# The feed-forward stage of a hybrid layer: split weights taken out, fp32 blocks made stationary, nine weight slots in place of five

## The chip, the cores and the metric

The kernel runs on all 8 cores of one Trainium2 chip, four cores to a die. Each core computes 64 of the 512 tokens of the output (its own window), and does so alone: the cores exchange nothing. The metric is the device time of the slowest core, in microseconds (us).

## The reference

One layer of width 1024 over 512 tokens. Four mixers (a gated delta net, a block attention, a latent attention, a state-space model) read one projection of the normed input, and their outputs go through `w_out`. The feed-forward network (FFN) behind them is what the change touches:

```python
x = x + jnp.concatenate([o_a, o_b, o_c, o_d], axis=-1) @ w_out
h = rmsnorm(x, norm2_g)
gate, val = jnp.split(causal_dwconv(h @ ffn_w_up, ffn_conv_w), 2, axis=-1)   # 1024 -> 2 * 2816, 3 taps over tokens
x = x + (jax.nn.silu(gate) * val) @ ffn_w_down                               # 2816 -> 1024
return rmsnorm(x, final_norm_g)
```

Everything is fp32. The FFN's weights are 1024 x 5632 and 2816 x 1024 numbers, 34.6 MB, and each core reads all of them.

## The kernel before

Each engine has one instruction stream, written by hand; semaphores tie them together. The mixers' part follows one list of steps, which the change leaves as it is. The FFN comes behind it.

**Weights.** They stand in HBM as units of 128 x 4096 fp32 (2.1 MB). SyncE (SP) issues a transfer for each unit in order (`sync`, L616 to L629): it waits until the unit's slot in SBUF is free (L617) and then issues one transfer, or two where the slot is in two pieces. A wait of SP holds up every unit behind it. Units 0 to 7 are the mixers' weights and `w_out`; units 8 to 18 are the 11 *up* units, each with the 256 gate and 256 value columns of one group `g`; units 19 to 24 are the *down* weights, four 128 x 1024 blocks `j` to a unit, and two in the last (22 blocks in all). The FFN uses five slots in turn: `rot`+`s5w` (buffers of the state-space part), `ring` 2, `ring` 0, the frame buffer `hT`, and `ring` 1.

**Split weights.** A quarter of a unit (128 x 1024) is a *quantum* `q`. ScalarE copies each quantum to `w_hi`, rounded to fp32r (`high`, L1298). VectorE or GpSimd then computes the rest, `w_lo = w - w_hi` (`lows`, L1689, and L1888); in the up part they take turns, in the down part GpSimd has every fourth. Both have five places, and `w_hi` of a quantum waits until the matmuls on the one five before are done (`w_used`). The activations are split in the same way, `h_hi` and `h_lo`. A quantum's raw slot comes free when `w_lo` is there.

**Up.** The 66 token columns (64 own and 2 before them) are stationary, and 512 weight columns move: per group 8 contraction blocks x 3 products (hi*hi, lo*hi, hi*lo). The result has tokens on the partitions. So ScalarE copies it to `upsb` (L1343, with the norm's factor per token), TensorE transposes it back in four pieces (L1003), and then come the three taps (ScalarE L1327, VectorE L1713), silu (L1332), the product `g_sb` (L1720) and its two parts in `g_parts` (L1722, L1723), which are written with both parts side by side.

**Down.** `g_parts` of block `j`, 128 columns wide (64 tokens, high and low), is stationary; `w_hi` and `w_lo` move in halves of 512. The two token halves of the result are added at the end (L1358, L1742), then comes the last norm and the store.

VectorE's stream in the FFN is: `lows`, taps of group g-1, `lows`, product and parts of group g-1.

Of the kernel before, what the change touches and what calls it, by code (L numbers as in the profile page):

```python
# [16 lines left out]
F32 = mybir.dt.float32  # L17
F32R = mybir.dt.float32r
# [6 lines left out]
RING = 3  # L25
SPLIT = 5
P = 128
# [75 lines left out]
TAIL = 3  # L103
WARM = 3
QUANTA = DPU * UPG + JF
# [117 lines left out]
def hybrid_core(nc, a):  # L223

    ctx = ExitStack()
    with ctx:
# [25 lines left out]
        gk = [sb(f"gk{p}", [P, L]) for p in range(PAIRS)]  # L252
        gv = [sb(f"gv{p}", [P, L]) for p in range(PAIRS)]
# [35 lines left out]
        stat = sb("stat", [WIN, 5])  # L289

        with ExitStack() as mixing:
            gdn = [mixing.enter_context(nc.sbuf_tensor(f"gdn{p}", [P, GDN], F32)) for p in range(PAIRS)]
            s5buf = mixing.enter_context(nc.sbuf_tensor("s5buf", [P, S5T + 4 * ST * WIN], F32))

        w_hi = sb("w_hi", [P, SPLIT, D], F32R)
        w_lo = sb("w_lo", [P, SPLIT, D], F32R)
        h2_hi = sb("h2_hi", [P, KD, WIN], F32R)
        h2_lo = sb("h2_lo", [P, KD, WIN], F32R)
        g_parts = sb("g_parts", [P, JF, 2, OWN], F32R)
        conv = [sb(f"conv{b}", [P, 4, OWN]) for b in range(2)]  # L300
        upsb = [sb(f"upsb{b}", [WIN, L]) for b in range(2)]
        g_sb = sb("g_sb", [P, 2, OWN])
# [7 lines left out]
        for p in range(PAIRS):  # L310
# [16 lines left out]
            s["state"] = gv[p][:].rearrange("p (c v) -> p c v", c=NCH)  # L327
# [26 lines left out]
        x3 = mok[0:OWN].rearrange("p a t -> p (a t)")  # L354
        junk = mov[0:WIN].rearrange("p b n -> p (b n)")
        gain = [gv[hf][0:OWN, :] for hf in range(2)]
        y_sb = [gk[hf][0:OWN, :] for hf in range(2)]
# [3 lines left out]
        S_FRAME, S_S5 = RING, RING + 1  # L361
        FFN_SLOTS = [S_S5, U_LATE % RING, U_OUT0 % RING, S_FRAME, (U_OUT0 + 1) % RING]
# [3 lines left out]
        def bank(b, n=L, at=0):  # L366
# [13 lines left out]
        slot_loaded = [sem(f"weights_loaded{s}") for s in range(RING + 2)]  # L380
# [42 lines left out]
        up_copied, up_t, up_tap, up_conv, up_silu, g_ready, first_half, x3_low, x3_ready, x3_sq, y_ready, up_mid, w_used = (  # L423
            sem(n) for n in ("up_copied", "up_transposed", "up_first_tap", "up_conv_done", "up_silu", "g_ready", "first_half",
                             "x3_low", "x3_ready", "x3_squares", "out_ready", "up_second_tap", "split_weights_used"))
        hi_ready = [sem(f"high_parts{s}") for s in range(SPLIT)]
        lo_ready = [sem(f"low_parts{s}") for s in range(SPLIT)]
# [54 lines left out]
        def quantum(q):  # L482

            u = U_UP0 + q // DPU
            pieces = slots[slot_of[u]]
            piece, at = divmod(q % DPU, DPU // len(pieces))
            return u, pieces[piece][:, D * at:D * at + D]

        def split(ready, q):

            return ready[q % SPLIT], q // SPLIT + 1
# [70 lines left out]
        for u in range(U_UP0, UNITS):  # L562
            q = DPU * (u - U_UP0)
# [9 lines left out]
        pool_lows = [q for q in range(QUANTA) if (q % 2 == 0 if q < DPU * UPG else q % 4 == 2)]  # L573
        dve_lows = [q for q in range(QUANTA) if q not in pool_lows]
# [28 lines left out]
        def _(sp):  # L603
# [10 lines left out]
            for u in range(1, UNITS):  # L614
# [14 lines left out]
                if u == U_UP0 + len(FFN_SLOTS):  # L629

                    for hf in range(2):
                        sp.dma_start(gain[hf], a["gain"][:, L * hf:L * hf + L].broadcast_to([OWN, L])).then_inc(s_gain, 16)
            for hf in range(2):
                sp.wait_ge(y_ready, hf + 1)
                sp.dma_start(a["out"][:, L * hf:L * hf + L], y_sb[hf]).then_inc(s_store, 16)
# [4 lines left out]
        def _(pe):  # L640
# [356 lines left out]
            def transposed(g):  # L997

                pe.wait_ge(up_copied, g + 1)
                if g >= 2:  # L1000
                    pe.wait_ge(up_conv, 4 * (g - 1))
                for m in range(4):
                    ins = pe.transpose(bank(6 + g % 2, WIN, WIN * m), upsb[g % 2][:, P * m:P * m + P],  # L1003
                                       ident[0:WIN, 0:WIN])
                ins.then_inc(up_t, 1)


            for g in range(UPG):
                out = bank(4 + g % 2)[0:WIN]
                if g >= 2:  # L1010
                    pe.wait_ge(up_copied, g - 1)
                for i in range(DPU):
                    q = DPU * g + i
                    pe.wait_ge(*split(lo_ready, q))
                    for k in (2 * i, 2 * i + 1):
                        if g == 0 and k % 4 == 0:
                            pe.wait_ge(h2_act, k // 4 + 1)
                        cols = slice(L * (k % 2), L * (k % 2) + L)
                        mm(out, h2_hi[:, k], w_hi[:, q % SPLIT, cols], k == 0, False)
                        mm(out, h2_hi[:, k], w_lo[:, q % SPLIT, cols], False, False)  # L1020
                        if g == 0 and k % 4 == 0:
                            pe.wait_ge(h2_dve, k // 4 + 1)
                        ins = mm(out, h2_lo[:, k], w_hi[:, q % SPLIT, cols], False, k == KD - 1)
                    ins.then_inc(w_used, 1)
                    if g and i == 1:
                        transposed(g - 1)

            for hf in range(2):  # L1030
                mm(bank(hf), C("ident", P, hi=WIN, off=HALO), x2[:, L * hf:L * hf + L], True, False)
            def down(j, hf):
                s = (DPU * UPG + j) % SPLIT
                for n, w in enumerate((w_hi, w_lo)):
                    ins = mm(bank(hf), g_parts[:, j].rearrange("p a t -> p (a t)"), w[:, s, L * hf:L * hf + L],
                             False, n == 1 and j == JF - 1)
                return ins

            for j in range(JF):
                if j == 2:  # L1040
                    transposed(UPG - 1)
                pe.wait_ge(*split(lo_ready, DPU * UPG + j))
                pe.wait_ge(g_ready, j // 2 + 1)
                ins = down(j, 0)
                if j < JF - TAIL:
                    down(j, 1).then_inc(w_used, 1)

            ins.then_inc(first_half, 1)
            for j in range(JF - TAIL, JF):
                down(j, 1).then_inc(w_used, 1)  # L1050
# [3 lines left out]
        def _(act):  # L1054
# [20 lines left out]
            for step, arg in ORDER:  # L1075
# [25 lines left out]
                elif step == "evac":  # L1101
# [7 lines left out]
                    if name == "k0":  # L1109
                        act.wait_ge(*used(name))  # L1110
                        act.activation(gk[0][:], k0_raw, ACT.Copy, scale=V("conv", 6 * 3 + 2)).then_inc(conv0, 1)
                    elif name in ("v0", "k1", "v1"):
                        p, j = int(name[1]), "qkv".index(name[0])
                        act.activation((gk if j == 1 else gv)[p][:], bank(b), ACT.Copy,
# [63 lines left out]
                elif step == "silu":  # L1178
# [7 lines left out]
                    t = gq[:].rearrange("p a t -> p (a t)") if name == "q" else (gk if name[0] == "k" else gv)[int(name[1])][:]  # L1186
# [19 lines left out]
                elif step == "gnorm":  # L1206
# [5 lines left out]
                    act.activation(t, gk[p][:], ACT.Square).then_inc(pre_act[p], 1)  # L1212
# [3 lines left out]
                elif step == "gates":  # L1216
# [7 lines left out]
                    kk = gk[p][:].rearrange("p (c i) -> p c i", c=NCH)  # L1224
# [686 lines left out]
```

## Time and profile before

| | |
|---|---|
| time, median of 3 runs | 413.51 us (413.3 to 414.12) |
| span of the profiled execution, slowest core (4) | 409.9 us |
| what the median has beyond that span | 3.6 us |
| spans of the 8 cores | 402.9 to 409.9 us |
| busy: TensorE, VectorE, ScalarE, GpSimd | 358.1, 246.9, 182.3, 130.2 us |
| moved by DMA | 56.6 MB per core |

How to read it: PE is TensorE's matmuls, PEld its weight loads, DVE VectorE, ACT ScalarE, POOL GpSimd, SP the engine that issues the transfers. Start times count from the first instruction of the span. TensorE's matmuls overlap one another, so the time from the start of one to the start of the next, its *pitch*, is what a row of many costs, not the mean duration of one. All plain matmuls have one line (L642), that of a helper.

### The profile page before, as it was taken

What the parts mean: (1) busy time and instruction counts of PE and PEld (TensorE: products, weight loads), DVE (VectorE), ACT (ScalarE), POOL (GpSimd) and SP (SyncE); (2) the same over time, 40 slices, a digit from 0 to 9 for tenths busy, and PEclk for the clock granted to TensorE, in tenths of its full rate; (3) what the DMA queues carried; (4) which work ended last, traced back from release to release, by engine and by line L of the source; (5) the groups of instructions that cost most, each with busy time, mean ns of one, the idle gap of its engine ahead of it and who ended that gap; (6) DMA issues with size and microseconds to landing.
All of it is one profiled execution on the core that took longest, in us unless ns stands there. A gap on an engine that the chain in (4) does not pass through costs nothing.

```text
span 409.9 us, 5099 instructions; the slowest of 8 cores (402.9 to 409.9 us)
## 1 busy us (share of the span) xinstructions
PE 358.1 (87%) x1900; PEld 250.7 (61%) x1900; DVE 246.9 (60%) x416; ACT 182.3 (44%) x331; POOL 130.2 (32%) x148
## 2 busy tenths in 40 slices
PE   5999894989999999999998999969968778786872
PEld 1446342868999968799986756625534444444642
DVE  3975696423521146212078433274999999999992
ACT  3326543253112020232266622358855666656762
POOL 9101995011100000015044000083944466632430
PEclk9899996886999999999999999988998989898888
DMA  8996505000000320032050830599976556664001
GB/s 191 327 284 215 204 3 205 2 0 0 2 2 0 101 106 2 0 90 118 2 205 0 305 134 0 204 310 316 317 290 230 205 215 235 257 254 167 2 0 26
DMA packets 6613, 56.61 MB, mean 138 GB/s; under 512 B 891, under 2 KB 891, under 8 KB 2877
## 3 DMA queue, kind: packets, MB, share of 16 engines
q1 hardware_dynamic: 6589, 56.30, 39.9%
q8 instruction: 15, 0.25, 0.3%
q14 instruction: 9, 0.07, 0.1%
HBM read 56.03 MB, written 0.26 MB: 137 GB/s over the span
## 4 chain that ended last, share of the span: by engine, by line
PE 51%; DVE 34%; issue 7%; ACT 5%; POOL 1%; DMA 1%; DVEq 0%; SPq 0%; POOLq 0%; ACTq 0%
PE ps L642 47%; DVE w_lo L1689 10%; DVE g_parts L1722 5%; DVE g_parts L1723 4%; DVE conv L1713 4%; PE ps L741 3%; DVE g_sb L1720 1%; DMA hT<-frame 1%; DVE hT L1422 1%; ACT w_hi L1298 1%; DVE q L1501 1%; PE ps L707 1%; DVE s5buf L1646 1%; ACT s5buf L1096 1%; DVE gv L1384 1%
## 5 line engine op out<-in xcount | busy, mean ns | idle before, releaser
L642 PE MATMUL ps<-hT,ring 128*128 128x512 f32 (+3 forms) x288 | 76.9, 421 | 4.8 <-DVE hT L1422 3.6
L642 PEld LDWEIGHTS ps<-hT,ring 128*128 128x128 f32 (+1 forms) x288 | 41.4, 189 | 33.9 <-issue 32.2
L642 PEld LDWEIGHTS ps<-gdn 128*128 128x128 f32 x448 | 55.6, 197 | 5.7 <-DVE gv L1591 2.7
L642 PE MATMUL ps<-gdn 128*128 128x64 f32 (+1 forms) x448 | 56.8, 278 | 1.3 <-DVE gv L1591 1.3
L642 PE MATMUL ps<-w_hi,h_hi 128*66 128x512 f32 x88 | 38.3, 436 | 17.3 <-DVE w_lo L1689 14.4
L1888 POOL TENSOR_TENSOR w_lo<-ring,w_hi 128x1024 fp32r<-128x1024 f32 x15 | 39.6, 2653 | 39.0 <-ACT w_hi L1298 39.0
L1298 ACT ACTIVATE w_hi<-ring 128x1024 fp32r<-128x1024 f32 x38 | 38.6, 1052 | 5.7 <-PE ps L642 5.5
L1689 DVE TENSOR_TENSOR w_lo<-ring,w_hi 128x1024 fp32r<-128x1024 f32 x23 | 37.2, 1633 | 5.8 <-ACT w_hi L1298 5.6
L1071 ACT ACTIVATE gdn<-ps 64x512 f32<-64x512 f32 x24 | 14.1, 589 | 55.6 <-PE ps L741 55.3
L1572 DVE TENSOR_TENSOR gdn<-ps,const 128x512 f32<-128x512 f32 x12 | 8.3, 692 | 48.5 <-PE ps L642 48.5
L642 PE MATMUL ps<-w_lo,h_hi 128*66 128x512 f32 x88 | 37.2, 422 | 0.0
L642 PE MATMUL ps<-w_hi,h_lo 128*66 128x512 f32 x88 | 36.7, 417 | 0.0
L642 PE MATMUL ps<-ring,hT 128*128 128x256 f32 x128 | 31.7, 401 | 0.0
L642 PEld LDWEIGHTS ps<-w_hi,h_hi 128*66 128x66 f32 x88 | 12.9, 147 | 29.9 <-DVE w_lo L1689 18.3
L642 PE MATMUL ps<-w_hi,g_parts 128*128 128x512 f32 x44 | 21.5, 488 | 8.1 <-DVE w_lo L1689 7.4
L642 PEld LDWEIGHTS ps<-ring,hT 128*128 128x128 f32 x128 | 25.1, 203 | 3.4
L1839 POOL MEMSET s5buf<- 128x528 f32 x1 | 0.5, 538 | 73.8 <-ACT su L1147 73.8
L1888 POOL TENSOR_TENSOR w_lo<-rot,w_hi 128x1024 fp32r<-128x1024 f32 x3 | 7.6, 2527 | 49.7 <-ACT w_hi L1298 49.7
L1722 DVE CAST g_parts<-g_sb 128x128 fp32r<-128x128 f32 x11 | 21.2, 1927 | 0.4
L1581 DVE TENSOR_TENSOR gdn<-gdn,ps 128x512 f32<-128x512 f32 x10 | 6.8, 686 | 22.5 <-PE ps L642 22.4
L642 PE MATMUL ps<-w_lo,g_parts 128*128 128x512 f32 x44 | 19.8, 449 | 0.0
L642 PEld LDWEIGHTS ps<-w_hi,h_lo 128*66 128x66 f32 x88 | 13.2, 149 | 10.0 <-issue 2.3
(313 smaller groups left out, 639.7 us busy)
## 6 DMA issues: line engine op xcount, KB each, us to landing
ring<-weights SPq DMA_DIRECT2D x16, 2048.0 KB, 8.5
hT<-weights SPq DMA_DIRECT2D x3, 2048.0 KB, 7.8
rot<-weights SPq DMA_DIRECT2D x4, 1024.0 KB, 5.9
s5w<-weights SPq DMA_DIRECT2D x4, 1024.0 KB, 8.6
hT<-frame SPq DMA_DIRECT2D x8, 256.0 KB, 7.4
ring<-weights SPq DMA_DIRECT2D x4, 512.0 KB, 10.8
const<-constants SPq DMA_DIRECT2D x1, 1610.0 KB, 16.0
ring<-weights SPq DMA_DIRECT2D x1, 1024.0 KB, 5.3
```

Of the source, the lines that this page charges most:

```text
L642: return pe.matmul(out, lhsT, rhs, start=start, stop=stop)
L707: ins = pe.transpose(bank(b, P, P * m), power[:, r, s0 + m, :], ident)
L741: ins = pe.transpose(YT[:, c, :], s["X"][:, c], ident)
L1071: act.activation(half(blocks_of[p]["Y"], e)[:, :, e, :], YT[:, :, CH * e:CH * e + CH], ACT.Copy).then_inc(invT_ready[p], 1)
L1298: act.activation(w_hi[:, q % SPLIT], raw, ACT.Copy).then_inc(split(hi_ready, q)[0], 1)
L1572: dve.tensor_tensor(s["M1"], ps3(4 + p), mask, ALU.mult).then_inc(m1_ready[p], 1)
L1581: dve.tensor_tensor(s["X"], s["X"], ps3(4 + p), ALU.subtract).then_inc(x_ready[p], 1)
L1689: dve.tensor_tensor(w_lo[:, q % SPLIT], quantum(q)[1], w_hi[:, q % SPLIT].bitcast(F32), ALU.subtract).then_inc(split(lo_ready, q)[0], 1)
L1713: dve.scalar_tensor_tensor(t, bank(6 + g % 2, OWN, WIN * m + tap), V("taps", 2 * JF * tap + m // 2 * JF + 2 * g + m % 2), t, ALU.mult, ALU ...
L1722: link(dve.tensor_copy(parts[:, :, 0], g_sb[:]))
L1723: dve.tensor_tensor(parts[:, :, 1], g_sb[:], parts[:, :, 0].bitcast(F32), ALU.subtract).then_inc(g_ready, 1)
L1888: pool.tensor_tensor(w_lo[:, q % SPLIT], quantum(q)[1], w_hi[:, q % SPLIT].bitcast(F32), ALU.subtract).then_inc(split(lo_ready, q)[0], 1)
```

## The change

TensorE now takes the weights as they lie in the slot, in fp32. In the up part a 128 x 128 block of weights is stationary and the 66 token columns move, so the result already has the channels on the partitions, and no transpose is needed. In the down part the 64 columns of `g_all` are stationary, and the two halves of the output's 1024 columns go to two strips of 64 of the array's columns (output partitions 0 to 63 and 64 to 127). The FFN's buffers are laid over dead ones, which together with the split buffers' room gives four more slots.

```diff
+        arena = sb("arena", [P, PAIRS * GDN + S5T + 4 * ST * WIN])
+        gdn = [arena[:, GDN * p:GDN * p + GDN] for p in range(PAIRS)]
+        s5buf = arena[:, PAIRS * GDN:]
...
-        FFN_SLOTS = [S_S5, U_LATE % RING, U_OUT0 % RING, S_FRAME, (U_OUT0 + 1) % RING]
+        slots += [[arena[:, UNIT * n:UNIT * n + UNIT]] for n in range(4)]
+        S_FRAME, S_S5, S_GDN, S_S5BUF = RING, RING + 1, RING + 2, RING + 5
+        FFN_SLOTS = [S_S5, S_S5BUF, U_LATE % RING, S_GDN, S_GDN + 1, S_GDN + 2, S_FRAME, U_OUT0 % RING,
+                     (U_OUT0 + 1) % RING]
...
-            UNIT_FREE[u] = [split(lo_ready, n) for n in range(q, min(q + DPU, QUANTA))]
+            UNIT_FREE[u] = [(up_done, u - U_UP0 + 1)] if u < U_DOWN0 else [(down_done, u - U_DOWN0 + 1)]
...
-            return {S_FRAME: [(pv_done, 2 * H)], S_S5: [(y_ps, 1)]}.get(slot_of[u], [])
+            first = {S_FRAME: [(pv_done, 2 * H)], S_S5: [(y_ps, 1)], S_S5BUF: [(y_ps, 1)]}
+            first.update({S_GDN + n: [(late_dve[p], MIXED) for p in range(PAIRS)] for n in range(3)})
+            return first.get(slot_of[u], [])
...
+            for g in range(UPG):
+                u = U_UP0 + g
+                pe.wait_ge(*loaded(u))
+                if g == 1:
+                    pe.wait_ge(row_diag, 1)
+                    mm(bank(6, WIN), ones[0:WIN], diag[:, 0]).then_inc(row_ps, 1)
+                if g >= 2:
+                    pe.wait_ge(up_scaled, g - 1)
+                for m in range(4):
+                    for k in range(KD):
+                        ins = mm(bank(4 + g % 2, FFN_COLS, FFN_COLS * m), weights_at(u, L * k + P * m, P), h2T[:, k],
+                                 k == 0, k == KD - 1)
+                ins.then_inc(up_done, 1)
+            def halves(lhsT, rhs, start, stop):
+                for hf in range(2):
+                    ins = mm(bank(0)[OWN * hf:OWN * hf + OWN], lhsT, rhs[hf], start, stop)
+                return ins
+            halves(C("ident", OWN, hi=WIN, off=HALO), [x2[:, L * hf:L * hf + L] for hf in range(2)], True, False)
+            for j in range(JF):
+                u = U_DOWN0 + j // DPU
+                if j % DPU == 0:
+                    pe.wait_ge(*loaded(u))
+                if j % 2 == 0:
+                    pe.wait_ge(g_ready, j // 2 + 1)
+                ins = halves(g_all[:, j], [weights_at(u, D * (j % DPU) + L * hf, L) for hf in range(2)], False, j == JF - 1)
+                if j % DPU == DPU - 1 or j == JF - 1:
+                    ins.then_inc(down_done, 1)
+            pe.wait_ge(x3_sq, 1)
+            for hf in range(2):
+                ins = mm(bank(1, 1)[OWN * hf:OWN * hf + OWN], istack, stat[:, 2:3])
+            ins.then_inc(x3_sum, 1)
...
-            for q in range(SPLIT):
-                high(q)
...
+            act.wait_ge(down_done, UNITS - U_DOWN0)
+            act.activation(junk[:, 0:L], bank(0), ACT.Square, accum_out=stat[:, 2:3]).then_inc(x3_sq, 1)
+            act.wait_ge(x3_sum, 1)
+            link(act.activation(stat[:, 3:4], bank(1, 1), ACT.Ln, scale=1.0 / D, bias=fixed[:, 0:1]))
+            act.activation(stat[:, 3:4], stat[:, 3:4], ACT.Exp, scale=-0.5).then_inc(x3_fac, 1)
...
+            for g in range(UPG):
+                dve.wait_ge(up_done, g + 1)
+                up = bank(4 + g % 2, 4 * FFN_COLS).rearrange("p (m t) -> p m t", m=4)[:, :, 0:WIN]
+                dve.tensor_tensor(up_sb[g % 2], up, rstd_row.unsqueeze(1).broadcast_to([P, 4, WIN]),
+                                  ALU.mult).then_inc(up_scaled, 1)
...
+                dve.tensor_tensor(g_all[:, 2 * g:2 * g + 2], conv[g % 2][:, 0:2], conv[g % 2][:, 2:4],
+                                  ALU.mult).then_inc(g_ready, 1)
+            dve.scalar_tensor_tensor(y_sb, bank(0), stat[:, 3:4], gain[:], ALU.mult, ALU.mult).then_inc(y_ready, 1)
...
-            for q in pool_lows:
-                pool.wait_ge(*split(hi_ready, q))
-                pool.tensor_tensor(w_lo[:, q % SPLIT], quantum(q)[1], w_hi[:, q % SPLIT].bitcast(F32),
-                                   ALU.subtract).then_inc(split(lo_ready, q)[0], 1)
```

SP's queue, from the load of the layer's own input window (`utok<-window`) on. Before:

```order
L621 DMA utok<-window 66x1024
L628 DMA rot<-weights 128x2048
L628 DMA s5w<-weights 128x2048
L628 DMA ring<-weights 128x4096 x2
L628 DMA hT<-weights 128x4096
L628 DMA ring<-weights 128x4096
L628 DMA rot<-weights 128x2048
L628 DMA s5w<-weights 128x2048
L632 DMA gv<-gain 64x512 x2
```

The same place now (`arena` holds the delta net's blocks and, behind them, the state-space part's buffer; its first row here is the slot `S_S5BUF`, the next three are the `S_GDN` slots):

```order
L611 DMA utok<-window 66x1024
L618 DMA rot<-weights 128x2048
L618 DMA s5w<-weights 128x2048
L618 DMA arena<-weights 128x4096
L618 DMA ring<-weights 128x4096
L618 DMA arena<-weights 128x4096 x3
L618 DMA hT<-weights 128x4096
L618 DMA ring<-weights 128x4096 x2
L618 DMA rot<-weights 128x2048
L618 DMA s5w<-weights 128x2048
L623 DMA rstd<-gain 64x512 x2
```

Three units now stand ahead of the three `arena` slots, which wait for the delta net's last VectorE instruction; `hT` and two of `ring` stand behind them.

VectorE, in the middle of the up part, one group. Before (two quanta's `w_lo`, the taps, the product and its parts):

```order
L1689 TENSOR_TENSOR w_lo<-ring,w_hi 128x1024
L1713 SCALAR_TENSOR_TENSOR conv<-ps,vec,conv 128x64 x8
L1689 TENSOR_TENSOR w_lo<-ring,w_hi 128x1024
L1720 TENSOR_TENSOR g_sb<-conv 128x128
L1722 CAST g_parts<-g_sb 128x2x64
L1723 TENSOR_TENSOR g_parts<-g_sb,g_parts 128x2x64
```

And now, from the residual sum (L1626) through the first group (`mok` holds the transposed activations, `const` the scaled result, `magz` the taps' result, `gkv` the product):

```order
L1626 TENSOR_TENSOR utok<-utok,ps 66x512 x2
L1630 TENSOR_SCALAR mok<-ps,vec 128x66 x4
L1633 TENSOR_SCALAR diag<-const,stat 66x66
L1640 TENSOR_TENSOR const<-ps,gate 128x264
L1646 SCALAR_TENSOR_TENSOR magz<-const,vec,magz 128x64 x8
L1651 TENSOR_TENSOR gkv<-magz 128x128
```

Four large instructions of a group are gone (two `w_lo`, two for the parts), one of 264 columns is new, and no `w_lo` stands ahead of the residual sum any more.

TensorE, end of the program now (L634 is its helper's line):

```order
L634 MATMUL ps<-mok,arena 128x66 x32
L634 MATMUL ps<-utok,const 64x512 x2
L634 MATMUL ps<-ring,gkv 64x512 x8
L634 MATMUL ps<-arena,gkv 64x512 x24
L634 MATMUL ps<-hT,gkv 64x512 x8
L634 MATMUL ps<-ring,gkv 64x512 x4
L634 MATMUL ps<-stat,const 64x1 x2
```

A unit of the up part is 32 matmuls of 66 columns, and a down block is two of 512 columns into 64 partitions each.

## Rows read from the trace of the kernel before

**Rows 1.** One stretch, busy us of PE, PEld, DVE, ACT, POOL; clock; DMA share; GB/s.

```profile
290.00:370.00 80.00, 62.42 (x262) 35.08 (x261) 79.07 (x119) 50.02 (x91) 43.95 (x18) 0.94 0.68 252
```

**Rows 2.** The chain that ended last, one group: start us, us, what.

```profile
297.43 1.23 DVE w_lo L1689
298.66 1.53 DVE conv L1713 x8
...
301.57 2.32 DVE g_parts L1722
303.91 2.38 DVE g_parts L1723
306.31 1.23 DVE w_lo L1689
```

**Rows 3.** SP's issues in order of time: start us, us, line, what.

```profile
224.74 0.35 SPq L628 DMA_DIRECT2D rot<-weights  x1
...
228.66 30.87 SPq L628 DMA_DIRECT2D ring<-weights  x2
265.22 0.33 SPq L628 DMA_DIRECT2D hT<-weights  x1
270.52 0.33 SPq L628 DMA_DIRECT2D ring<-weights  x1
```

**Rows 4.** VectorE in order of time, around the end of the mixers.

```profile
261.25 0.28 DVE L1614 SCALAR_TENSOR_TENSOR mix<-ps,vec,gz 128x66 f32<-128x66 f32 x1 [1.45 <-PE ps L642]
...
273.20 1.27 DVE L1699 TENSOR_TENSOR utok<-utok,ps 66x512 f32<-66x512 f32 x2
```

**Rows 5.** Stretches as in rows 1: cores 3, 4 and 5, then core 2 earlier.

```profile
270.00:290.00 20.00, 16.03 (x66) 9.54 (x66) 13.14 (x22) 14.01 (x27) 12.39 (x5) 0.83 0.99 297
270.00:290.00 20.00, 16.04 (x66) 9.19 (x65) 13.24 (x20) 13.84 (x27) 12.51 (x5) 0.83 1.00 308
270.00:290.00 20.00, 19.48 (x84) 11.45 (x84) 13.71 (x22) 18.52 (x35) 12.44 (x6) 0.87 1.00 322
...
225.00:230.00 5.00, 5.00 (x30) 3.13 (x28) 2.29 (x8) 3.69 (x8) 0.00 (x0) 1.00 1.04 411
```

**Rows 6.** TensorE in order of time: fp32 matmuls of the new shapes or near them.

```profile
176.85 3.69 PE L642 MATMUL ps<-hT,ring 128*128 128x66 f32 x32
...
223.55 0.70 PE L642 MATMUL ps<-s5buf,s5w 128*32 128x66 f32 x32
...
262.04 0.68 PE L642 MATMUL ps<-probT,hT 128*64 128x66 f32 x8
...
265.12 5.37 PE L642 MATMUL ps<-ring,mix 128*66 128x512 f32 x12
```

**Rows 7.** 128 x 128 blocks at the lower clock, and that stretch as in rows 1.

```profile
87.14 1.91 PE L707 MATMUL ps<-const,s5buf 128*128 128x128 f32 x8
87.00:89.00 2.00, 2.00 (x11) 1.85 (x9) 0.00 (x0) 1.58 (x3) 0.00 (x0) 0.50 0.00 0
```

**Rows 8.** Instructions by line and shape: busy us, mean ns of one, idle before.

```profile
L1713 DVE SCALAR_TENSOR_TENSOR conv<-ps,vec,conv 128x64 f32<-128x64 f32 x88 | 17.8, 273 | 0.0
L1327 ACT ACTIVATE conv<-ps,vec 128x64 f32<-128x64 f32 x44 | 10.0, 304 | 0.0
L1639 DVE TENSOR_TENSOR s5buf<-ps,rot 128x264 f32<-128x264 f32 x8 | 2.9, 425 | 1.0 <-PE ps L642 1.0
```

**Rows 9.** All engines in order of time: the end.

```profile
403.16 0.62 ACT L1361 ACTIVATE mov<-mok 64x512 f32<-64x512 f32 x1
403.68 0.19 ACT L1361 ACTIVATION_READ_ACCUMULATOR mov<-mok 64x1 f32 x1
...
404.94 0.29 ACT L1364 ACTIVATE stat<-stat,fixed 64x1 f32<-64x1 f32 x1 [0.22 <-DVE stat L1745]
405.57 1.41 DVE L1749 SCALAR_TENSOR_TENSOR gk<-mok,stat,gv 64x512 f32<-64x512 f32 x2 [0.67 <-ACT stat L1365]
406.34 1.16 SPq L635 DMA_DIRECT2D out<-gk  x2
```

More of the change, by code:

```diff
@@ L17 @@
 F32 = mybir.dt.float32
-F32R = mybir.dt.float32r
 BF16 = mybir.dt.bfloat16
@@ L25 @@
 RING = 3
-SPLIT = 5
+FFN_COLS = 66
 P = 128
@@ L251, in hybrid_core @@
         aneg = sb("aneg", [P, 1])
-        gk = [sb(f"gk{p}", [P, L]) for p in range(PAIRS)]
-        gv = [sb(f"gv{p}", [P, L]) for p in range(PAIRS)]
+        gkv = sb("gkv", [P, 4, L])
+        gk, gv = ([gkv[:, 2 * j + p, :] for p in range(PAIRS)] for j in range(2))
         gq = sb("gq", [P, PAIRS, QT])
@@ L288, in hybrid_core @@
         mix = sb("mix", [P, KD, WIN])
[L289 to L302, printed above, removed]
+        stat = sb("stat", [P, 6])
+        arena = sb("arena", [P, PAIRS * GDN + S5T + 4 * ST * WIN])
+        gdn = [arena[:, GDN * p:GDN * p + GDN] for p in range(PAIRS)]
+        s5buf = arena[:, PAIRS * GDN:]
+        h2T = mok[:].rearrange("p a t -> p (a t)")[:, 0:KD * FFN_COLS].rearrange("p (k t) -> p k t", k=KD)
+        up_sb = [const[:, CO["ropec"] + 4 * WIN * b:CO["ropec"] + 4 * WIN * b + 4 * WIN].rearrange("p (m t) -> p m t", m=4)
+                 for b in range(2)]
+        conv = [magz[:].rearrange("p s t -> p (s t)")[:, 4 * OWN * b:4 * OWN * b + 4 * OWN].rearrange("p (m t) -> p m t", m=4)
+                for b in range(2)]
+        g_all = gkv[:].rearrange("p j t -> p (j t)")[:, 0:JF * OWN].rearrange("p (j t) -> p j t", j=JF)
+        rstd_row = gate[:, 0, :]
         def frame(k, first=0, n=L):
@@ L379, in hybrid_core @@
             "constants_loaded", "vectors_loaded", "window_loaded", "gain_loaded", "stored"))
-        slot_loaded = [sem(f"weights_loaded{s}") for s in range(RING + 2)]
+        slot_loaded = [sem(f"weights_loaded{s}") for s in range(RING + 6)]
         first_loaded = [sem(f"first_tile_loaded{m}") for m in range(3)]
@@ L422, in hybrid_core @@
             "out_product", "x2_ready", "x2_squares", "h2_transposed", "h2_by_scalar", "h2_by_vector"))
[L423 to L427, printed above, removed]
+        up_done, up_scaled, up_tap, up_mid, up_conv, up_silu, g_ready, row_diag, row_ps, row_ready, down_done = (
+            sem(n) for n in ("up_in_psum", "up_scaled", "up_first_tap", "up_second_tap", "up_conv_done", "up_silu", "g_ready",
+                             "norm_diagonal2", "norm_row_ps", "norm_row_ready", "down_done"))
+        x3_sq, x3_sum, x3_fac, y_ready = (sem(n) for n in ("x3_squares", "x3_sums", "x3_factor", "out_ready"))
         def C(name, w=None, lo=0, hi=P, off=0):
@@ L1002, in transposed @@
                 for m in range(4):
[L1003 to L1026, printed above, removed]
@@ L1030, in _ @@
-            for hf in range(2):
[L1031 to L1046, printed above, removed]
@@ L1475, in _ @@
                         dve.wait_ge(conv0, conv_n)
-                        taps(gk[0][:], b, 0, 2, name).then_inc(k0_conv, 1)
+                        taps(gk[0], b, 0, 2, name).then_inc(k0_conv, 1)
                     elif name in ("v0", "k1", "v1"):
@@ L1480, in _ @@
                         dve.wait_ge(conv0, conv_n)
-                        taps((gk if j == 1 else gv)[p][:], b, 0, 2 * j + p, name).then_inc(free, 1)
+                        taps((gk if j == 1 else gv)[p], b, 0, 2 * j + p, name).then_inc(free, 1)
                     elif name == "q":
@@ L1680, in _ @@
                                       ALU.mult).then_inc(diag_ready, 1)
-            low_n = [0]
-            def lows(upto):
-                while low_n[0] < len(dve_lows) and dve_lows[low_n[0]] <= upto:
-                    q = dve_lows[low_n[0]]
-                    dve.wait_ge(*split(hi_ready, q))
-                    dve.tensor_tensor(w_lo[:, q % SPLIT], quantum(q)[1], w_hi[:, q % SPLIT].bitcast(F32),
-                                      ALU.subtract).then_inc(split(lo_ready, q)[0], 1)
-                    low_n[0] += 1
-            lows(SPLIT - 1)
             dve.wait_ge(s_win, 16)
```

162 lines of the change are left out of this document (44 added, 118 removed).

## The prediction

> **What bounds the kernel now.** I read the chain of waits first, then the busy time by stretch, SP's issues, and the matmuls by shape. In the FFN the chain stays on VectorE: `w_lo`, taps, product, both parts, next `w_lo`, with one group every 306.31 - 297.43 = 8.88 us [rows 2]. VectorE is busy 79.07 of 80 us there, TensorE 62.42, and the DMA queues move 252 GB/s at a share of 0.68 [rows 1]. So VectorE's splitting sets the pace of the FFN, and neither TensorE nor the loads do. What lies ahead of the FFN is not touched: up to the product of the last mixer at 261.53 us [rows 4] I take every time as it is.
>
> **What goes, and where the bound moves.** All of the chain's `w_lo` and parts go. What is left to VectorE per group, by the nearest rows, is one product over 264 columns from PSUM (0.43), eight taps at 17.8 / 88 = 0.20 (1.62) and a product over 128 columns (0.3). It also waits for ScalarE's four taps, at 10.0 / 44 = 0.23 each (0.91) [rows 8]. Together that is 3.3 us in place of 8.9. Three things can set the pace now: VectorE at 3.3 us, TensorE, or the loads.
>
> **TensorE.** An up unit is 32 matmuls of a 128 x 128 fp32 block against 66 columns. The mixers run exactly 32 of that shape in 3.69 us, a pitch of 0.11 [rows 6]; so 3.6 us a unit at the full clock. At the lower clock eight blocks of 128 x 128 take 1.91 us, of which some 0.35 is the last one's run-out: a pitch of 0.22, so 7.1 us a unit [rows 7]. For the down part, 12 fp32 matmuls of 512 columns into one strip took 5.37 us, 0.43 each with the run-out off [rows 6]. Two strips can run together or one behind the other. Where one strip of 64 is used over and over, 8 matmuls of 66 columns take 0.68 us, which is 0.065 each with 0.23 of run-out off; where four strips of 32 take turns, 32 of them take 0.70 us, 0.015 each [rows 6]. That is a quarter, so the strips do overlap, and I take the 64-column ones to do so too. A down block is then 0.43 us at the full clock (bounds 0.43 and 0.86), and a unit of four blocks 1.7 us, or 3.4 at the lower clock (6.9 if the strips don't overlap).
>
> **The loads.** A unit is 128 x 4096 x 4 bytes = 2.10 MB. In SP's new order three units stand first. They can go out from 224.7 us, since their slots are free then or 4 us later [rows 3], and they have landed long before the FFN. Behind them stand the three delta-net slots, which wait for 261.53 us [rows 4]. `hT` (free at 265.2) and `ring` 1 (free at 270.5 [rows 3]) are no later than their turn: three units of 2.1 MB are under way ahead of them. From there on the queue should never starve. The first reused slot needs the first up unit done, at about 277 us, while six units are queued, and each slot after that is free well before its turn as long as TensorE keeps up. So from 261.6 us one stream runs to the end: 11 + 5.5 - 3 = 13.5 units = 28.3 MB, and 0.26 MB of the final gain, 28.6 MB in all.
>
> Its rate is the number that matters. From 270 to 290 us all eight cores stream at a share of 0.99 or 1.00. Their eight rows go from 297 to 322 GB/s, with a mean of 305.5; the slowest core's is 308 [rows 5]. A core reaches 411 while others pause [rows 5], so the cores take bandwidth from one another, and in the new kernel none pauses. I take 305.5: 28.6 / 0.3055 = 93.5 us, 6.9 us a unit. The Trainium skill (HBM Reference, Specifications) puts the share of a core at about 358 GB/s while both cores of a pair stream. By that rule the stream would last 79.8 us instead of 93.5; I hold to the rows, 15% lower, since they show this very pattern of transfers.
>
> 6.9 us a unit is above VectorE's 3.3 and TensorE's 3.6, and just under TensorE's 7.1 at the lower clock. So the loads become the bound.
>
> **The sum**, on the slowest core's span. The three slots are issued at 261.6; 0.9 us until bytes flow is a choice (an issue alone takes 0.33 [rows 3]). 262.5 + 93.5 = 356.0 us for the last byte. The unit before has landed 3.4 us earlier, and TensorE clears its 3.4 us of work in that time even at the lower clock, which I take, as it is idle half of the time or more. Then two blocks: 2 x 0.86 and 0.3 of run-out = 2.0, so 358.0. The end: ScalarE's square and its read-out 0.62 + 0.19, two one-column matmuls with their waits 0.4, logarithm and exponent 0.6, VectorE 0.75 for one 512-column product where there were two in 1.41, with gaps 2.7 in all [rows 9]; SP issues the store at 360.7. From there to the end it was 409.9 - 406.34 = 3.6 us [rows 9]: 364.3. The residual sum, which began 2.7 us behind the last output product (270.5 [rows 6] against 273.20 [rows 4]) with a `w_lo` ahead of it, comes earlier; that is worth nothing here, since TensorE has three units in hand and has caught up with the loads by the sixth. If the loads had no part in it, it would be worth those 2.7 us. The median stands 413.5 - 409.9 = 3.6 us above the span: 364.3 + 3.6 = 367.9. The cores are up to 7 us apart, and those that finish first leave bandwidth to the others, for which I take off 1: **367 us**, 46 us or 11% less.
>
> **Rival 1: the stream is faster.** 225 to 230 us shows 411 GB/s on one core [rows 5], and less traffic by compute engines might help. At 330 GB/s the stream takes 86.6 us and the time is 361. With the page's 358 it ends at 342.3 and the time is 354. Against it: eight cores over 20 us stand within 297 and 322 [rows 5].
>
> **Rival 2: TensorE can't keep up.** It works 3.6 of 6.9 us in the up part and a quarter of it in the down part, so the clock may fall; it was 0.50 at 87 us [rows 7] and 0.83 on average over 270 to 290 [rows 5]. In the up part that limits itself, since at 7.1 us a unit TensorE has no pauses left. If it stays low throughout, the up part ends at 273 + 11 x 7.1 = 351, the down part with overlapping strips 19 later at 370, and the end adds 6.3: 376.4, so 380. If the strips also run one behind the other, 38 later in place of 19, it is 399. Against it: over 290 to 370 us, with TensorE waiting a fifth of the time, the clock was 0.94 [rows 1]. The Trainium skill (TensorE: Matmul & The Clock Gate, Part 1) has the low clock as the default state that activity releases; that rule is what this rival needs.
>
> **Rival 3: slower than before.** With only 66 columns to move against each block, the weight loads may not hide behind the matmuls. Hidden, the pitch is 0.11 [rows 6]. At the lower clock a load of 0.22 [rows 7] and 66 columns behind it (twice the 0.06 of the full clock, from the strips' 0.015 x 4) make 0.34: 352 x 0.34 = 120 us. With the down part at 38 us: 273 + 120 + 38 + 6.3 + 3.6 = 441, slower by 27. It becomes slower than before from a pitch of (413.5 - 3.6 - 6.3 - 273 - 38) / 352 = 0.26 us on. Against it: every row of 128 x 128 blocks, at both clocks, has the load hidden.
>
> **Rival 4: nothing comes of it.** That needs the stream at 28.6 MB / 139 us = 206 GB/s. The queues had a share of 0.68 when they moved 252 [rows 1], so they are not full at that.
>
> **Chances.** The loads at 295 to 320 GB/s with TensorE in step, 363 to 371 us: 0.62. Rival 1: 0.14. Rival 2, anything from 372 on and still faster than before: 0.21. Rival 3: 0.02. Rival 4: 0.01. The range reaches into rivals 1 and 2, from 357 to 379 us, and leaves out the page's rate and a TensorE that is slow throughout. A measurement of this kernel tells 0.2% (0.8 us) from no change. Faster 0.97, same 0.01, slower 0.02.
>
> **What the new profile should show.** The DMA share near 1.0 without a break from 262 to about 356 us at some 305 GB/s. TensorE idle in the FFN, released by the transfers of weights, about 3 us a unit in the up part and 3 to 5 in the down part. 32 matmuls of 66 columns in 3.7 us where the clock is full. Pairs of strips with starts close together and 0.43 us a pair. VectorE busy under half. Wrong it would be if TensorE or VectorE were the one that is waited for in the middle of the FFN, or if SP waited for a slot there and the queues ran dry.

## The result: 454.5 us, 10% slower

The changed kernel takes 454.46 us (median of 4 runs, 454.23 to 455.11) against 413.4 (413.19 to 414.12) in the runs beside it: a ratio of 1.099, 95% interval 1.098 to 1.101. The prediction was 367 us, and faster. The span of the profiled execution is 452.5 us (core 7), its cores go from 444.4 to 452.5. In some executions of these programs two or more cores stand at a lower granted clock and the time is some per cent longer; the medians and ratios here leave those out.

The profile after, as [rows 1] but in shorter pieces: us, busy us of PE, PEld, DVE, ACT, POOL, clock, DMA share, GB/s.

```profile
core 7: us, PE busy (x) PEld busy (x) DVE busy (x) ACT busy (x) POOL busy (x), PEclk, DMA share, GB/s
273.00:274.00 1.00, 0.47 (x4) 0.33 (x4) 0.46 (x3) 1.00 (x5) 0.00 (x0) 1.00 1.10 328
274.00:275.00 1.00, 0.49 (x5) 0.52 (x5) 0.41 (x3) 0.97 (x3) 0.00 (x0) 1.00 1.26 311
275.00:276.00 1.00, 1.00 (x10) 1.00 (x10) 0.25 (x1) 0.32 (x2) 0.00 (x0) 0.85 0.71 229
276.00:277.00 1.00, 1.00 (x7) 1.00 (x7) 0.00 (x0) 0.00 (x0) 0.00 (x0) 0.50 1.08 328
...
300.00:424.00 124.00, 124.00 (x583) 124.00 (x582) 21.44 (x90) 12.35 (x45) 0.00 (x0) 0.50 0.39 141
...
426.00:428.00 2.00, 2.00 (x8) 0.68 (x6) 1.84 (x9) 0.79 (x2) 0.00 (x0) 0.50 0.00 0
428.00:430.00 2.00, 2.00 (x8) 0.51 (x6) 0.00 (x0) 0.80 (x1) 0.00 (x0) 0.68 0.00 0
430.00:432.00 2.00, 2.00 (x12) 0.64 (x10) 0.00 (x0) 0.00 (x0) 0.00 (x0) 1.00 0.00 0
```

TensorE is busy without a gap from 275 to 446.7 us, the end of its work on the weights. From 276 us on, through the whole up part, its granted clock is 0.50, the lower level (1.2 GHz). The down part begins at 424.2; its matmuls move 512 columns, and 5 us into it the clock is back at 1.00. VectorE is busy 21 of 124 us where it had 79 of 80 [rows 1], and the DMA share is 0.39. The chain that ended last (start us, us, what) is TensorE alone where it was VectorE [rows 2]:

```profile
272.26 0.47 PE ps L985 x4
...
272.83 0.94 ACT mok L1276 x4
273.77 0.74 issue
274.51 172.20 PE ps L634 x798
446.73 0.70 ACT mov L1303 x2
```

SP shows the pace of a unit (start us, us; one reused slot comes free with each up unit; compare [rows 3]):

```profile
263.38 1.27 SPq L618 DMA_DIRECT2D arena<-weights  x3
266.99 0.33 SPq L618 DMA_DIRECT2D hT<-weights  x1
267.37 5.24 SPq L618 DMA_DIRECT2D ring<-weights  x2
...
301.44 0.33 SPq L618 DMA_DIRECT2D arena<-weights  x1
315.09 0.33 SPq L618 DMA_DIRECT2D ring<-weights  x1
```

One up unit takes 13.65 us (315.09 - 301.44), twice my 7.1 for the lower clock and almost four times my 3.6 for the full one. Two things are in this: the clock, and a factor of two in my own reading.

**The factor of two.** The row of [rows 6] stands in the new trace as before (start us, us):

```profile
178.63 3.69 PE L634 MATMUL ps<-hT,ring 128*128 128x66 f32 x32
```

and the up part's matmuls by shape are these (count; busy us, mean ns of one; idle before):

```profile
L634 PE MATMUL ps<-mok,arena 128*128 128x66 f32 x320 | 68.9, 421 | 0.0
L634 PE MATMUL ps<-mok,ring 128*128 128x66 f32 x192 | 41.4, 421 | 0.0
...
L634 PE MATMUL ps<-mok,hT 128*128 128x66 f32 x64 | 13.9, 421 | 0.0
```

With `rot` and `s5w` at 64 each these are 704 records, for 11 x 32 = 352 matmuls in the code. **The trace records each of these fp32 matmuls twice.** So the row of "x32" that I took for one unit's work [rows 6] is 16 matmuls, and 12 records of 512 columns are 6 matmuls. The pitch of a 128 x 128 fp32 block is 0.22 us at the full clock and 0.427 at the lower one, and an fp32 matmul of 512 columns takes 0.86. The fp32r matmuls of before have one record each (88 for 88), at a pitch of 0.23 for 512 columns, and the fp32 transposes of before have one as well (44 for 44). The Trainium skill (FP8 and Floating Point Precision, TensorE Precision Notes) says that true fp32 takes four passes through the array; 0.86 against 0.23, 3.7 times, agrees. The counts could have told me: the kernel before has 56 matmuls of 128 x 66 against `hT`, and its page says x112.

### The profile page after: what moved, and what is told of

The parts are those of the page before. It is cut to its first block, busy times and chain, and to the rows that moved or that the text cites. A ratio compares the mean times of both kernels' runs of the same rounds, so it can differ in the third digit from the quotient of the medians.

```text
span 452.5 us, 5607 instructions; the slowest of 8 cores (444.4 to 452.5 us)
## 1 busy us (share of the span) xinstructions
PE 430.1 (95%) x2302; PEld 347.8 (77%) x2302; DVE 148.8 (33%) x359; ACT 111.8 (25%) x247; POOL 59.6 (13%) x121
## 4 chain that ended last, share of the span: by engine, by line
PE 82%; DVE 8%; ACT 3%; issue 3%; POOL 1%; DMA 1%; SPq 0%; DVEq 0%; ACTq 0%; POOLq 0%
PE ps L634 79%; PE ps L733 2%; DMA hT<-frame 1%; DVE hT L1363 1%; DVE q L1442 1%; PE ps L699 1%; DVE arena L1587 1%; ACT arena L1074 1%; DVE gkv L1325 0%; DVE gq L1325 0%; DVE arena L1590 0%; DVE rows L1453 0%; DVE rows L1462 0%; DVE utok L1458 0%; DVE arena L1580 0%
## 5 line engine op out<-in xcount | busy, mean ns | idle before, releaser
L634 PE MATMUL ps<-hT,ring 128*128 128x512 f32 (+3 forms) x288 | 78.2, 426 | 4.8 <-DVE hT L1363 3.6
L634 PE MATMUL ps<-mok,arena 128*128 128x66 f32 x320 | 68.9, 421 | 0.0
L634 PEld LDWEIGHTS ps<-mok,arena 128*128 128x128 f32 x320 | 68.6, 333 | 0.0
L634 PEld LDWEIGHTS ps<-hT,ring 128*128 128x128 f32 (+1 forms) x288 | 42.0, 191 | 34.2 <-issue 31.8
L634 PEld LDWEIGHTS ps<-arena 128*128 128x128 f32 x448 | 55.6, 197 | 5.7 <-DVE gkv L1532 2.7
L634 PE MATMUL ps<-arena 128*128 128x64 f32 (+1 forms) x448 | 56.8, 278 | 1.3 <-DVE gkv L1532 1.3
L634 PE MATMUL ps<-mok,ring 128*128 128x66 f32 x192 | 41.4, 421 | 0.0
L634 PEld LDWEIGHTS ps<-mok,ring 128*128 128x128 f32 x192 | 41.2, 333 | 0.0
L634 PE MATMUL ps<-ring,hT 128*128 128x256 f32 x128 | 32.2, 406 | 0.0
L634 PEld LDWEIGHTS ps<-ring,hT 128*128 128x128 f32 x128 | 25.5, 206 | 3.5
L1646 DVE SCALAR_TENSOR_TENSOR magz<-const,vec,magz 128x64 f32<-128x64 f32 x88 | 18.2, 280 | 13.3 <-ACT magz L1295 13.3
L634 PE MATMUL ps<-mok,rot 128*128 128x66 f32 x64 | 14.5, 403 | 1.0 <-ACT mok L1276 1.0
L634 PE MATMUL ps<-mok,s5w 128*128 128x66 f32 x64 | 15.1, 416 | 0.0
L634 PE MATMUL ps<-ring,mix 128*66 128x512 f32 x32 | 14.8, 600 | 0.0
L634 PEld LDWEIGHTS ps<-mok,rot 128*128 128x128 f32 x64 | 13.8, 315 | 1.1 <-ACT mok L1276 1.1
L634 PEld LDWEIGHTS ps<-mok,s5w 128*128 128x128 f32 x64 | 14.3, 327 | 0.0
L1522 DVE TENSOR_TENSOR arena<-arena,ps 128x512 f32<-128x512 f32 x10 | 6.8, 686 | 22.5 <-PE ps L634 22.4
L634 PE MATMUL ps<-mok,hT 128*128 128x66 f32 x64 | 13.9, 421 | 0.0
```

The costliest lines, as they stand in the source:

```text
L634: return pe.matmul(out, lhsT, rhs, start=start, stop=stop)
L1522: dve.tensor_tensor(s["X"], s["X"], ps3(4 + p), ALU.subtract).then_inc(x_ready[p], 1)
L1646: dve.scalar_tensor_tensor(t, up_sb[g % 2][:, m, tap:tap + OWN], V("taps", 2 * JF * tap + m // 2 * JF + 2 * g + m % 2), t, ALU.mult, ALU.a ...
```

## Is it the clock, and what sets it?

Two theories went in. **P**: TensorE's pauses ahead of the up part (0.33 and 1.0 us, with only short transposes between) let the clock fall, and the stream behind them leaves it there. **S**: a stream of 66-column matmuls against 128-column loads can't hold the full clock, pause or no pause. All runs are compared with the kernel before on the same chip, whose median there was 413.1 to 413.4 us.

### Four runs on the clock

**e1, 128 moving columns** in place of 66:

```diff
-FFN_COLS = 66
+FFN_COLS = 128
```

> The changed kernel with 128 columns moving against each block of the up part in place of 66 (62 of them old data whose results nobody reads). The number of matmuls, their weight loads and everything else stay. Theory S (the clock stays at 0.50 because the stream of 66 columns to a 128-column weight load doesn't ask for more): the clock goes to 1.00 within the first unit, a unit takes 7.0 us in place of 13.66, the up part ends 73 us earlier and the time is about 379 to 385 us. Theory P (the clock fell in the pause ahead of the up part and nothing of this kind brings it back): no change, 454. Theory M (the moved columns and not the weight loads set the pitch of 0.427 us): 128 / 66 times the pitch, the up part 140 us longer, about 595.

**e2, the pauses filled**, still with 66 columns:

```diff
+            def filler(n=1):
+                for _ in range(n):
+                    mm(bank(7).rearrange("p (r t) -> p r t", r=4), ones[:], ones[:].unsqueeze(1).broadcast_to([P, 4, P]))
+            filler()
             for k in range(KD):
+                if k == 4:
+                    filler()
...
+            filler(2)
             pe.wait_ge(h2_act, 1)
```

> The changed kernel with four matmuls of 512 columns, whose result nobody reads, put into TensorE's pauses between the last output product and the first block of the up part (one ahead of the transposes, one between them, two behind). Theory P (the clock fell in that pause and then can't rise): the clock stays at 1.00 into the up part and on, a unit takes 7.0 us, about 380 us. Theory S (the stream itself doesn't hold the clock): it falls within the first units, 454 to 457 us.

**e3, a wide bf16 matmul** behind three of four column blocks as well:

```diff
+                    if m < 3:
+                        mm(bank(7)[0:WIN], ident16[:], mask16[:])
```

> The kernel with the pauses filled, and in the up part one bf16 matmul of 512 columns more behind three of each unit's four column blocks (33 in all, result unread). Theory S: if one wide matmul in eight is enough to hold the clock at 1.00, the units take 7.0 + 3 x 0.21 = 7.7 us and the time is about 388; if it isn't, the clock falls as before and the time is 454 + 11 x 3 x 0.43 = 468. Theory P: as with the pauses filled alone, plus 7 us: 387.

**e5, tokens stationary, fp32 weights moving** (with the copy and the transposes of before):

```diff
-                for m in range(4):
-                    for k in range(KD):
-                        ins = mm(bank(4 + g % 2, FFN_COLS, FFN_COLS * m), weights_at(u, L * k + P * m, P), h2T[:, k],
-                                 k == 0, k == KD - 1)
+                for k in range(KD):
+                    ins = mm(bank(4 + g % 2)[0:WIN], h2T[:, k, 0:WIN], weights_at(u, L * k, L), k == 0, k == KD - 1)
+                    if g and k == 4:
+                        transposed(g - 1)
```

> The changed kernel (unsplit fp32, nine slots, its down part) with the operands of the up part as before the change: 66 token columns stationary, 512 weight columns moving, ScalarE's copy and four transposes per group. Eight fp32 matmuls of 512 columns a unit at 0.85 us (now counted as two records each) are 6.8 us at the full clock and 13.6 at the lower one. Theory S: wide matmuls bring the clock to 1.00 as they did in the down part of the changed kernel, a unit takes 7.2 us with its transposes, about 380 us. Theory P: the clock stays at 0.50 to the end of the up part, about 455.

| | median us | ratio to before, 95% |
|---|---|---|
| e1, 128 columns | 381.6 | 0.922 to 0.928 |
| e2, pauses filled, 66 columns | 382.7 | 0.919 to 0.930 |
| e3, pauses filled, wide fillers | 388.3 | 0.932 to 0.945 |
| e5, tokens stationary | 381.2 | 0.921 to 0.925 |

Beside these, e3 had two executions at 410.6 and 410.9 us and e5 one at 402.3.

Each of the two small edits takes 72 or 73 us away by itself. S in its plain form has fallen: e2 runs the very stream of 66 columns at the full clock from end to end, on all eight cores. Here are stretches of e2 (core 3, columns as above):

```profile
276.00:278.00 2.00, 2.00 (x18) 1.76 (x16) 0.25 (x1) 0.20 (x1) 0.00 (x0) 1.00 0.96 287
...
280.00:290.00 10.00, 10.00 (x92) 10.00 (x92) 2.38 (x10) 2.88 (x7) 0.00 (x0) 1.00 1.01 323
290.00:310.00 20.00, 20.00 (x181) 20.00 (x181) 7.14 (x30) 4.12 (x15) 0.00 (x0) 1.00 0.99 335
...
330.00:350.00 20.00, 20.00 (x181) 20.00 (x181) 5.73 (x24) 3.81 (x14) 0.00 (x0) 1.00 0.99 340
```

and two of SP's issues that follow on consecutive units:

```profile
291.01 0.33 SPq L618 DMA_DIRECT2D arena<-weights  x1
298.16 0.33 SPq L618 DMA_DIRECT2D ring<-weights  x1
```

7.15 us a unit in place of 13.65: 11 x 6.50 = 71.5 us, and the two kernels are 454.5 - 382.7 = 71.8 apart. (The 2.5 us that the down part loses before its clock is back and the 1.9 us that e2's fillers take nearly cancel.) e3's fillers inside the units cost 5.6 us and add nothing to that. e5 shows that at the full clock it doesn't matter which operand is stationary: eight matmuls of 0.86 or 32 of 0.22 are the same unit. P alone has not won either. e1 keeps the pauses, and nothing is filled. On four of its cores (0, 1, 6 and 7) the clock is 1.00 all through 268 to 280 us, so such pauses need not be followed by a fall; on its slowest it falls, but comes back:

```profile
274.00:276.00 2.00, 2.00 (x14) 2.00 (x13) 0.25 (x1) 0.07 (x1) 0.00 (x0) 0.58 1.01 336
276.00:278.00 2.00, 2.00 (x12) 2.00 (x12) 0.00 (x0) 0.00 (x0) 0.00 (x0) 0.57 0.91 262
278.00:280.00 2.00, 2.00 (x20) 2.00 (x20) 0.00 (x0) 0.00 (x0) 0.00 (x0) 1.00 1.08 328
```

e1 also shows that the moved columns don't set the pitch (theory M, 595 us, is out): 128 cost the same 7.15 us a unit as 66. So it was at the lower clock too; in this row of the same core four matmuls (8 records) go by until the next row's start, (277.48 - 275.77) / 4 = 0.43 us each:

```profile
275.77 1.92 PE L634 MATMUL ps<-mok,rot 128*128 128x128 f32 x8
277.48 1.18 PE L634 MATMUL ps<-mok,s5w 128*128 128x128 f32 x8
```

That leaves the loads of 128 stationary columns, of which PEld is full (10.00 of 10 us above); no run had a narrower stationary block in the up part, so this is argued and not shown.

So a third theory, **H**: a pause can let the clock fall; in this kernel the stream of 66 columns holds the full clock once it has it, and doesn't bring it back; the one of 128 does. What e2 doesn't tell apart is the pauses and the short transposes between them, since its fillers stand among both.

### Three runs on H

**e6 and e7** put one pause of about 4 us into the middle of the up part, e6 with 66 and e7 with 128 columns, both with the earlier pauses filled. **e11** is the changed kernel as it is, with one burst ahead of the third unit:

```diff
                 if g >= 2:
                     pe.wait_ge(up_scaled, g - 1)
+                if g == 4:                       # e6, e7
+                    pe.wait_ge(g_ready, 4)
...
+                if g == 2:                       # e11
+                    for n in range(8):
+                        mm(bank(7).rearrange("p (r t) -> p r t", r=4), ones[:], ones[:].unsqueeze(1).broadcast_to([P, 4, P]))
```

> The kernel with the pauses filled and 66 moving columns (382.7 us), with one pause of some 4 us put in the middle of the up part: ahead of its fifth unit TensorE waits for the product of the fourth. Theory H (a pause lets the clock fall, and a stream of 66 columns holds the full clock but doesn't bring it back): the remaining 7 units take 13.66 us each in place of 7.14, 382.7 + 4 + 46 = about 432 us. Theory B (the low clock belongs to the beginning of the feed-forward part or to the load of the whole chip, not to a pause): 387.

> The same pause and the same filled pauses, but 128 moving columns. Theory H with the moved columns as what brings the clock back: the pause itself and a few us at the lower clock, 386 to 392 us. If the weight loads or the count of matmuls are what counts, it goes like its twin with 66 columns, about 432.

> The changed kernel as it is, pause and 66 columns, with one burst of eight fp32 matmuls of 512 columns (result unread) ahead of the third up unit. Theory H: two units pass at the lower clock (2 x 6.6 us lost), the burst brings the clock to 1.00 at a cost of some 9 us, and the 66-column stream then holds it: 382 + 13 + 9 = about 404 us, 50 us less than without the burst. If a stream of 66 columns can't hold the clock (theory S), it falls again: 454 + 9 = 463.

e6 took 434.1 us (ratio 1.046 to 1.053), within 2 us of theory H: one pause of 4 us costs 51. e11 took 400.4 us (0.965 to 0.975), 54 less than the changed kernel, though it has eight more matmuls of 0.86 us. Their stretches, e6 first (core 0; the pause is at 305), then e11 (core 6; the burst starts at 299):

```profile
300.00:304.00 4.00, 4.00 (x38) 4.00 (x38) 1.82 (x9) 0.31 (x1) 0.00 (x0) 1.00 1.05 344
304.00:308.00 4.00, 1.42 (x13) 1.28 (x12) 1.41 (x6) 1.06 (x4) 0.00 (x0) 0.84 0.91 303
308.00:312.00 4.00, 2.83 (x14) 2.86 (x14) 0.97 (x5) 0.31 (x1) 0.00 (x0) 0.50 1.06 338
...
350.00:370.00 20.00, 20.00 (x96) 20.00 (x95) 4.76 (x20) 2.75 (x10) 0.00 (x0) 0.50 0.43 157
```

```profile
276.00:301.00 25.00, 25.00 (x113) 23.97 (x113) 2.95 (x12) 3.94 (x11) 0.00 (x0) 0.50 0.99 334
301.00:310.00 9.00, 9.00 (x29) 4.62 (x28) 1.81 (x9) 0.31 (x1) 0.00 (x0) 0.83 1.00 319
310.00:320.00 10.00, 10.00 (x92) 10.00 (x92) 2.39 (x10) 1.37 (x5) 0.00 (x0) 1.00 0.78 285
320.00:365.00 45.00, 45.00 (x405) 45.00 (x405) 14.29 (x60) 8.24 (x30) 0.00 (x0) 1.00 0.63 234
```

The same stream, as busy and with the same instructions, runs at 0.50 in e6 and at 1.00 in e11; what differs is the clock that it found. All eight cores say so: 0.50 over 312 to 400 us in e6, 1.00 over 310 to 371 in e11.

e7's time says little: its six executions go from 394.6 to 401.3 us with one at 435.8, and in the profiled one cores 4 and 5 stand at a third clock, 0.81, from 316 us on. Its clock says more. This is core 5 (the pause is at 300):

```profile
304.00:308.00 4.00, 3.90 (x23) 3.93 (x24) 0.00 (x0) 0.00 (x0) 0.00 (x0) 0.66 1.09 313
308.00:312.00 4.00, 4.00 (x35) 4.00 (x34) 0.00 (x0) 0.00 (x0) 0.00 (x0) 0.91 0.98 367
312.00:316.00 4.00, 4.00 (x38) 4.00 (x38) 1.72 (x8) 1.06 (x4) 0.00 (x0) 1.00 1.00 340
316.00:320.00 4.00, 4.00 (x33) 4.00 (x32) 0.66 (x3) 0.31 (x1) 0.00 (x0) 0.81 1.04 356
```

The fall at the pause is undone within a unit or two. On the other six cores the clock is 0.97 on average over 300 to 350 us and 1.00 from 316 on, and their spans are 377.5 to 386.8 us. That is H's side, on the cores of one execution.

### Two runs on the steps that lay behind the clock

**e4, half of each up sum**, with 128 columns, asks what comes next once TensorE is fast enough. **e8**, with 128 columns as well, sends both halves of a down block to one strip, the second into another bank, so the second half of the output is left out.

```diff
-                    for k in range(KD):                                       # e4
+                    for k in range(KD // 2):
...
+                                 k == 0, k == KD // 2 - 1)
...
+            def one_strip(j, rhs, stop):                                      # e8
+                mm(bank(0)[0:OWN], g_all[:, j], rhs[0], False, stop)
+                return mm(bank(1)[0:OWN], g_all[:, j], rhs[1], j == 0, stop)
```

> The kernel with 128 moving columns, with only the first four of the eight contraction blocks of each up product (it leaves out half of the up part's sum). TensorE then has 16 matmuls a unit, 3.6 us at the full clock. If the loads set the next bound, as the prediction had it for the whole change, the stream of 28.6 MB at the 335 GB/s of the last profiles ends at 262.5 + 85 = 348 us of the span, and the time is about 360 us, with TensorE waiting for weights in the up part. If the stream is no bound (TensorE and VectorE at 3.6 us a unit), about 342. If pauses let the clock fall and it stays low, a unit is again 7 us and the time 380.

> The kernel with 128 moving columns, with both halves of each down block sent to the same strip of 64 array columns (the second half into another bank that nobody reads: it leaves the second half of the down product out). If the two strips ran at the same time, the 22 pairs now cost 0.85 us more each, 18.7 in all: 400 us. If they ran one behind the other before as well, no change: 381.6.

e4 took 363.8 us (0.878 to 0.883), 4 above the expectation. Its slowest core waits for the loads, in the up part and to the end. The longest piece of its chain is a transfer (start us, us):

```profile
300.38 49.61 DMA hT<-weights
```

Who waited for whom from 275 to 356 us (us in total, times, longest):

```profile
PEld ps L634 <- DMA arena<-weights: 8.9, 4, 3.3
...
PE ps L634 <- DMA arena<-weights: 6.1, 4, 2.4
```

TensorE in order of time, with what it waited for:

```profile
344.19 3.65 PE L634 MATMUL ps<-arena,gkv 128*64 128x512 f32 x16 [0.52 <-DMA arena<-weights]
350.03 3.65 PE L634 MATMUL ps<-hT,gkv 128*64 128x512 f32 x16 [2.19 <-DMA hT<-weights]
353.52 1.89 PE L634 MATMUL ps<-ring,gkv 128*64 128x512 f32 x8
```

And two stretches, columns as above, with a DMA share of 1.00 throughout:

```profile
280.00:310.00 30.00, 27.76 (x247) 27.38 (x245) 18.42 (x80) 11.75 (x43) 0.00 (x0) 1.00 1.01 332
310.00:340.00 30.00, 21.00 (x106) 12.16 (x108) 6.71 (x29) 5.06 (x16) 0.00 (x0) 0.87 1.00 341
```

So the loads are the bound behind TensorE, with the last full unit at about 350 us. e8 took 400.8 us (0.968 to 0.972), 19.2 more than e1, where 18.7 was expected if the two strips run at the same time and nothing if they don't. A unit of four blocks takes 7.03 us on one strip (first row, e8) and 3.60 on two (second row, e2):

```profile
382.48 7.03 PE L634 MATMUL ps<-hT,gkv 128*64 128x512 f32 x16
```

```profile
369.88 3.60 PE L634 MATMUL ps<-hT,gkv 128*64 128x512 f32 x16
```

### The slots, and the best version

**e9** is e1 with the five slots of before; **e10** is e1 with nine short bf16 matmuls in the pauses.

```diff
-        FFN_SLOTS = [S_S5, S_S5BUF, U_LATE % RING, S_GDN, S_GDN + 1, S_GDN + 2, S_FRAME, U_OUT0 % RING,
-                     (U_OUT0 + 1) % RING]
+        FFN_SLOTS = [S_S5, U_LATE % RING, U_OUT0 % RING, S_FRAME, (U_OUT0 + 1) % RING]      # e9
...
+                    mm(bank(7)[0:WIN], ident16[:], mask16[:])                              # e10: 2, 3 and 4 of them
```

> The kernel with 128 moving columns and the five slots of before in place of nine. Up units take TensorE 7.14 us and the stream 6.3 us a unit, so four units in flight are more than enough in the steady part. Only the start can suffer: one unit less lies ready at 262 us, and the slots in the delta net's blocks are gone, so the third unit goes out at about 262 as before. Expected within 2 us of the nine slots (381.6), so the slots are no part of the change's time. If the nine slots matter: 385 or more.

> Both remedies together, and the pauses filled with nine short bf16 matmuls in place of four long ones: 128 moving columns keep what falls from staying down, the fillers keep it from falling. On the slowest core of the kernel with 128 columns the first unit took 1.9 us longer at the lower clock; that is what there is to gain: 379 to 380 us. If fillers delay the first unit by as much as they save, 381 to 382.

e9's executions go from 381.9 to 383.3 us with one at 403.6, against 381.4 to 383.0 of e1, on different chips: that the four slots are worth anything here is not shown. e10 took 380.6 us (380.4 to 380.9; ratio 0.920 to 0.926), 33 us under the kernel before and 74 under the changed one. It has the lowest median of the versions that compute everything, but its interval overlaps those of e1, e2 and e5, so which of the four is best stays open.

## Where the prediction was right and where it was wrong

- **What bounds the kernel before, and what goes.** Right: VectorE's splitting was the bound and has gone.
- **TensorE's price. Wrong, and the first failed step:** "The mixers run exactly 32 of that shape in 3.69 us". They were 32 records of 16 matmuls. A unit is 7.15 us at the full clock, not 3.6; a down unit 3.6, not 1.7; at the lower clock 13.65, not 7.1. With the right count TensorE and not the loads would have been the forecast's bound at the full clock: 276.4 (e2's first block) + 11 x 7.15 + 20.0 for the down part (0.9 for its first products, 22 x 0.86, 0.2 of run-out) gives 375.1, where e2 has 375.2. With my terms behind it (2.7 + 3.6 + 3.6 - 1) that is 384, for e2's 382.7; e2's time stands only 1.8 us above its slowest core's span, where I had 3.6. This is the way from 367 to 382.7.
- **The clock. Wrong, and the step that turned the sign:** rival 2's "In the up part that limits itself, since at 7.1 us a unit TensorE has no pauses left". It had no pauses left for 150 us, and the clock stayed at 0.50; the pauses before that were enough. The rule that I set beside that rival, from the Trainium skill (TensorE: Matmul & The Clock Gate, Part 1), that the low clock is the default and activity releases it, held in the down part, in e1, in e7 and behind e11's burst; in the changed kernel's up part a TensorE that the trace calls busy for 150 us was not released, and the measurement decides. Rival 2 had the right place and direction, and about half of the price: with the records counted rightly its 380 would have been 273 + 11 x 13.65 + 38 + 6.3 + 3.6 = 471. The measured time is lower since the clock came back in the down part, which took 22.5 us (424.2 to 446.7) and not 38.
- **Slower than before (rival 3, 0.02).** Its outcome came, but not its mechanism. A load and the columns behind it don't add up, at either clock, as 128 columns cost what 66 do; but the load isn't hidden behind the matmul either, as I read the rows: it seems to be the longer of the two. Its threshold, 0.26 us a matmul, was passed: the pitch was 0.427.
- **The loads.** The mechanism was right, the place in the order wrong. Over 280 to 345 us the eight cores of e2 moved 327 to 338 GB/s, not 305.5, so rival 1's 330 was the better rate. The Trainium skill's 358 (HBM Reference, Specifications) lay above what was measured, as my rows lay below. In e4 the last full unit landed at about 350. In e2 it is no bound: SP's last reuse waits for TensorE.
- **Strips overlap.** Right in kind (e8: 19.2 us), wrong in size by the same factor of two: 0.86 us a pair. My ground for it was weak, as the rows that I compared differ in the width of the strip too; e8 is the test.
- **The end** took 449.18 - 446.71 = 2.5 us to the store's issue, for my 2.7. **The residual sum** comes earlier as said. Ahead of a stream bound by TensorE that should be worth its time after all, but no run has it alone.
- **VectorE's group** takes 3.6 us in the trace (424.32 to 427.89), for my 3.3, and is hidden.

## What to carry to other kernels

Before a duration is multiplied, count the records of a loop whose trips you know: the fp32 matmuls stood in this trace twice. Read the granted clock at the start of a long stream of matmuls that move few columns: here the stream kept the clock that it found, and filling two pauses of 1.3 us together ahead of it took 72 us off. Filling the pauses, or moving as many columns as the weight load takes anyway, are edits of a few lines, each worth a run of its own.

## What was not expected of the hardware

The same instructions, with TensorE busy all the time, ran at both clocks for 60 us and more (e2 and e11 at 1.00, e6 and the changed kernel at 0.50). Moving 128 columns against a 128 x 128 fp32 block costs no more than 66, 7.15 us for 32. Why 66 columns don't bring the clock back and 128 do was not tried further and stays open; widths between them were not run. What e7's time would be without the clock of 0.81 on two of its cores is open as well.
